# Hybrid decoder step on eight cores: low parts of the weights written over the landed weights, ten landing buffers given back by TensorE

## The chip, the cores and the metric

The kernel runs on all 8 NeuronCores of one Trainium2 chip, each core with its own tokens and the full weights. The metric is the device time of the slowest core in microseconds. Every core reads 196 MB, almost all of it weights.

## The reference, cut to what matters

One layer over 16 learned meta tokens and a prompt of 512 tokens, and over 8 sample tokens, one to a core. All in float32:

```
z  = rms_norm(h) @ w_in                     # 2048 x 4608: conv gates and value | q | k | v
ya = gate_b * conv3(gate_c * x_conv)        # gated short convolution
yb = sliding_window_attention(rope(q), rope(k), v, sinks)      # window 128, 16 heads, 4 kv heads
h  = h + concat(rms_norm(ya), rms_norm(yb)) @ w_out            # 2048 x 2048
h  = h + (silu(rms_norm(h) @ w_gate) * (rms_norm(h) @ w_up)) @ w_down    # 2048 x 5632, twice, and back
y  = rms_norm(h)                            # final gain
```

The outputs are y, the new keys and values of the window, and the last rows of the convolution's input.

## The kernel before

A core owns 64 prompt tokens, two tokens ahead of them for the convolution, and one sample token: a block of 67 (BLK). For keys and values alone it also computes a window of 128 earlier tokens.

The weights come as 184 units of 1 MB: four k-tiles (UK) of 128 rows by 512 columns, in the order in which they are used. Units 0 to 3 are keys and values, 4 to 11 queries, 12 to 35 the convolution's columns, 36 to 51 w_out, 52 to 139 gate and up in 11 rounds of 8 units, 140 to 183 w_down. The activations are the stationary side of every matmul and the weights the moving side, 512 columns at a time.

Each float32 product is made of three matmuls in the type float32r: high part of the activation by high part of the weight, high by low, low by high (lines 418, 419, 420). So each unit passes four stages:

- **SP** (line 376 on) walks over all units and issues the load of unit n into `raw[:, n % RAW]`, with RAW = 6 buffers. From unit 6 on it first waits at lines 379 and 380 until the low parts of unit n-6 are made, by DVE (`lo_made`) and by POOL (`lo_pool`). Between the units it issues x_t (units 0 to 3), five small loads after unit 4, and x_blk after unit 12.
- **ScalarE** (`hi`, lines 633 and 637) rounds raw to `w_hi[:, n % SPLIT]`, SPLIT = 4 buffers, once the unit has landed and TensorE is done with unit n-4 (`unit_done`).
- **VectorE** (`lo`, lines 849 and 854) and **GpSimd** (`lo`, line 1128) subtract: `w_lo = raw - w_hi`, VectorE the first 1664 of the 2048 columns, GpSimd the last 384, again into 4 buffers.
- **TensorE** (`unit`, from line 402) waits for both low parts and runs 12 matmuls a unit (24 in units 0 to 3, which have two outputs), and counts `unit_done` up by one.

Unit 0 and the last nine units (FINE) are loaded and split in four parts each.

All other work is written into these five programs at fixed unit numbers, as `if n == ...`. VectorE makes the rotated keys and values after its low part of unit 7, the queries after 10 and 14, the maxima and probabilities of attention after 21 to 27. ScalarE has the exponentials after 23 to 25. GpSimd convolves after units 27 and 37. TensorE has the scores after unit 19, transposes and the values after 20 to 34. An engine does these in the order of its program, so a low part behind such a step waits for it.

Of the kernel before, what the change touches and what calls it, by code (L numbers as in the profile page):

```python
# [22 lines left out]
F32 = mybir.dt.float32  # L23
F32R = mybir.dt.float32r
# [5 lines left out]
P = 128  # L30
# [35 lines left out]
UNIT = UK * CHUNK  # L66
ROW = UNIT + 128
KV_DIM = N_KV * HEAD
RAW = 6
SPLIT = 4  # L70
AHEAD = SPLIT - 1
N_POOL = 384
N_DVE = UNIT - N_POOL
# [42 lines left out]
def fine_before(n):  # L116

    return sum(f < n for f in FINE)


def hi_parts(n, k=UK - 1):

    return n + (UK - 1) * fine_before(n) + (k + 1 if n in FINE else 1)


def lo_parts(n, k=UK - 1):

    return n + (UK - 2) * fine_before(n) + ((1, 1, 2, 3)[k] if n in FINE else 1)


class Semaphores:

    def __init__(self, sem):

        self.xt_in = [sem(f"xt_in{i}") for i in range(KT // UK)]
        self.x_blk_in = sem("x_blk_in")
        self.raw_in = [sem(f"raw_in{i}") for i in range(RAW)]
        self.part_in = {n: [sem(f"part_in{n}_{k}") for k in range(UK)] for n in FINE}
# [97 lines left out]
def build(nc, t):  # L236

    ctx = ExitStack()
    with ctx:
        def sb(name, shape, dt=F32, c=ctx):  # L240
            return c.enter_context(nc.sbuf_tensor(name, shape, dt))

        raw = sb("raw", [P, RAW, UNIT])
        w_hi = sb("w_hi", [P, SPLIT, UNIT], F32R)
        w_lo = sb("w_lo", [P, SPLIT, UNIT], F32R)
        par = sb("par", [P, N_PAR])
        tab = sb("tab", [P, N_TAB])
        ident = sb("ident", [P, P])
# [86 lines left out]
        s = Semaphores(lambda name: ctx.enter_context(nc.semaphore(name)))  # L335
        block = ctx.enter_context(nc.Block())

        def unit_src(n):
            if n < U_OUT:
                return t["w_in"][n, :, 0:UNIT]  # L340
            if n < U_FF:
                return t["w_out"][n - U_OUT, :, 0:UNIT]
            if n < U_DOWN:
                return t["w_ff"][n - U_FF, :, 0:UNIT]
            return t["w_down"][n - U_DOWN, :, 0:UNIT]
# [4 lines left out]
        def k_part(k):  # L350
            return slice(CHUNK * k, CHUNK * k + CHUNK)
# [8 lines left out]
        def store(engine, cols):  # L360

            engine.dma_start(t["y"][0:OWN, cols], y[O0:SMP, cols]).then_inc(s.y_stored, 16)
            engine.dma_start(t["y"][OWN:OWN + 1, cols], y[SMP:BLK, cols]).then_inc(s.y_stored, 16)
# [6 lines left out]
        @block.sync  # L370
        def _(sp):

            for n in range(U_END):
                if n < KT // UK:

                    four = slice(UK * n, UK * n + UK)
                    sp.dma_start(x_t[:, four, :], t["x_t"][:, four, :]).then_inc(s.xt_in[n], 16)
                if n >= RAW:
                    sp.wait_ge(s.lo_made, lo_parts(n - RAW))
                    sp.wait_ge(s.lo_pool, n - RAW + 1)  # L380
                if n in FINE:
                    for k in range(UK):
                        sp.dma_start(raw[:, n % RAW, k_part(k)], unit_src(n)[:, k_part(k)]).then_inc(s.part_in[n][k], 16)  # L383
                else:
                    sp.dma_start(raw[:, n % RAW, :], unit_src(n)).then_inc(s.raw_in[n % RAW], 16)
                if n == KT // UK:
                    sp.dma_start(tab[:, :], t["tab"]).then_inc(s.tab_in, 16)
                    sp.dma_start(ident[:, :], t["ident"]).then_inc(s.ident_in, 16)
                    sp.dma_start(kc[:, :, 0:WINDOW], t["kc"]).then_inc(s.kc_in, 16)
                    sp.dma_start(vc[:, :], t["vc"]).then_inc(s.vc_in, 16)  # L390
                    sp.dma_start(state[:, :, :], t["state"]).then_inc(s.state_in, 16)
                if n == X_ORDER:
                    sp.dma_start(x_blk[0:OWN, :], t["x_blk"][0:OWN, :]).then_inc(s.x_blk_in, 16)
                    sp.dma_start(x_blk[OWN:BLK, :], t["x_blk"][OWN:BLK, :]).then_inc(s.x_blk_in, 16)

            sp.wait_ge(s.y_made, 1)
            store(sp, Y_DVE)
            sp.wait_ge(s.y_stored, 4 * 16)

        @block.tensor  # L400
        def _(pe):
            mm = nc.tensor.matmul

            def unit(n, outs, a_hi, a_lo, k0, first, last, ready=None):

                for k in range(UK):
                    if ready:
                        pe.wait_ge(ready, k0 + k + 1)
                    if n in FINE:
                        pe.wait_ge(*((s.lo_pool, n + 1) if k == POOL_TILE else (s.lo_made, lo_parts(n, k))))  # L410
                    elif k == 0:
                        pe.wait_ge(s.lo_made, lo_parts(n))
                    elif k == N_DVE // CHUNK:
                        pe.wait_ge(s.lo_pool, n + 1)
                    w = [part[:, n % SPLIT, k_part(k)] for part in (w_hi, w_lo)]
                    for out, cols in outs:
                        hi, lo = a_hi[:, k0 + k, cols], a_lo[:, k0 + k, cols]
                        mm(out, hi, w[0], start=first and k == 0, stop=False)  # L418
                        mm(out, hi, w[1], start=False, stop=False)  # L419
                        done = mm(out, lo, w[0], start=False, stop=last and k == UK - 1)  # L420
                done.then_inc(s.unit_done, 1)
# [103 lines left out]
            for n in range(U_OUT):  # L525
# [11 lines left out]
                if n == U_C + 4 * UK:  # L537
                    pe.wait_ge(s.u_placed, 2)
                unit(n, outs, x_hi, x_lo, UK * q, q == 0, q == UK - 1, ready=s.x_lo if c == 0 else None)
                if n == 4:  # L540
                    sum_squares()
# [22 lines left out]
            for c in range(N_OUT):  # L564
                for q in range(UK):
                    n = U_OUT + UK * c + q
# [24 lines left out]
            for r in range(FF_ROUNDS):  # L591
                for m in range(2 * UK):
                    n = U_FF + 2 * UK * r + m
                    if m % UK == 0 and r == 0:
                        pe.wait_ge(s.h1_made, 2 * 2 + 2)
                    if m % UK == 0 and r == 1:
                        pe.wait_ge(s.h1_made, 2 * 3 + 2)
                    if m == 0 and r >= 2:
                        pe.wait_ge(s.f_made, r - 1)
                    q = m % UK  # L600
                    unit(n, [(ff_ps[r][m // UK], all_cols)], hn2_hi, hn2_lo, UK * q, q == 0, q == UK - 1,
                         ready=s.hn2_lo if n < U_FF + UK else None)
                    if n == U_FF:
                        turn_h1(3)
                    if r and m == 1:
                        turn_f(r - 1)


            for c in range(N_OUT):
                for q in range(D_UNITS):  # L610
                    n = U_DOWN + D_UNITS * c + q
# [221 lines left out]
        def _(dve):  # L833
# [6 lines left out]
            def lo(n):  # L840

                if n in FINE:
                    for k in range(UK):
                        if n == 0:
                            x_low(k)
                        if k == POOL_TILE:
                            continue
                        dve.wait_ge(s.hi_made, hi_parts(n, k))
                        dve.tensor_tensor(w_lo[:, n % SPLIT, k_part(k)], raw[:, n % RAW, k_part(k)],  # L849
                                          w_hi[:, n % SPLIT, k_part(k)].bitcast(F32), ALU.subtract  # L850
                                          ).then_inc(s.lo_made, 1)
                    return
                dve.wait_ge(s.hi_made, hi_parts(n))
                dve.tensor_tensor(w_lo[:, n % SPLIT, 0:N_DVE], raw[:, n % RAW, 0:N_DVE],  # L854
                                  w_hi[:, n % SPLIT, 0:N_DVE].bitcast(F32), ALU.subtract).then_inc(s.lo_made, 1)

            def x_low(k):

                dve.wait_ge(s.x_hi, k + 1)
                dve.scalar_tensor_tensor(out=x_lo[:, k, :], in0=x_t[:, k, :], scalar=gain(G1, k),  # L860
                                         in1=x_hi[:, k, :].bitcast(F32), op0=ALU.mult, op1=ALU.subtract
                                         ).then_inc(s.x_lo, 1)
# [172 lines left out]
            for n in range(U_END):  # L1035
                if 0 < n < KT // UK:
                    for k in range(UK * n, UK * n + UK):
                        x_low(k)
                lo(n)
                if n == KT // UK:  # L1040
                    dve.wait_ge(s.x_squared, KT // UK)
# [69 lines left out]
        def _(pool):  # L1111
# [12 lines left out]
            def lo(n):  # L1124

                cols = k_part(POOL_TILE) if n in FINE else slice(N_DVE, UNIT)
                pool.wait_ge(s.hi_made, hi_parts(n, POOL_TILE))
                pool.tensor_tensor(w_lo[:, n % SPLIT, cols], raw[:, n % RAW, cols],  # L1128
                                   w_hi[:, n % SPLIT, cols].bitcast(F32), ALU.subtract).then_inc(s.lo_pool, 1)

            def convolve(h):
# [169 lines left out]
```

## Time and profile before

| | us |
|---|---|
| median of three timed runs | 634.7 (634.13 to 635.64) |
| the profiled execution | 632.79 |
| its span on core 4, the slowest | 631.2 |
| its spans over the eight cores | 624.7 to 631.2 |
| TensorE busy, core 4 | 599.3 |
| GpSimd busy | 492.5 |
| VectorE busy | 444.5 |
| ScalarE busy | 401.6 |
| mean granted TensorE clock, core 4 | 0.851 of full |
| DMA | 197.92 MB, 314 GB/s over the span |

All rows below are of core 4. Matmuls overlap in the profile: one takes about 0.43 us from its start to its modelled end, while the next starts after 0.26 us, so their rate is read from the starts. The time of GpSimd's subtraction contains time in which it stands beside VectorE's: alone it takes 1.0 us, beside it 2.7 us.

### The profile page before, as it was taken

Reading aid. Unit: us, or ns where it says so; the run is one execution under the profiler, and the core shown is the slowest. Engines: PE = TensorE matmul, PEld = TensorE weight load, DVE = VectorE, ACT = ScalarE, POOL = GpSimd, SP = SyncE. Lnnn points to the kernel's source line nnn. Section 1 sums busy time; section 2 is a strip of 40 time slices with the busy share of each in tenths; the row PEclk is TensorE's granted clock in tenths of the full one; section 3 lists DMA queues with packets and bytes.
Section 4 is the critical chain, followed back from the end, with each engine's and each line's share of the span. In section 5 each row is a group of like instructions: output and inputs, shape, how many; then the busy total and the mean of one; then the engine's idle time right before and its main releaser. Section 6 shows DMA issues by size and latency. Waiting matters only on the chain.

```text
span 631.2 us, 8046 instructions; the slowest of 8 cores (624.7 to 631.2 us)
## 1 busy us (share of the span) xinstructions
PE 599.3 (95%) x2450; PEld 360.7 (57%) x2450; DVE 444.5 (70%) x361; ACT 401.6 (64%) x358; POOL 492.5 (78%) x219
## 2 busy tenths in 40 slices
PE   3998998899799999999999999999999999999993
PEld 2665564466456656656656566566565655555552
DVE  4999869969598876666666666666666666665981
ACT  4665569575687776666566666665666666666762
POOL 2767675967899887888988888888888888988740
PEclk9989998898988888888888888888888888888897
DMA  8999999898699999999999999999999999999931
GB/s 235 335 338 300 333 328 352 308 303 278 216 290 343 346 322 343 342 340 344 347 342 331 339 345 344 344 338 338 340 338 335 333 334 337 335 337 323 310 121 34
DMA packets 33044, 197.92 MB, mean 314 GB/s; under 512 B 4012, under 2 KB 4678, under 8 KB 10596
## 3 DMA queue, kind: packets, MB, share of 16 engines
q1 hardware_dynamic: 32408, 195.93, 92.5%
q0 software_dynamic: 368, 1.23, 0.6%
q8 instruction: 21, 0.34, 0.3%
q10 hardware_dynamic: 226, 0.24, 0.2%
q14 instruction: 21, 0.17, 0.1%
HBM read 196.17 MB, written 1.21 MB: 313 GB/s over the span
## 4 chain that ended last, share of the span: by engine, by line
PE 83%; DMA 4%; POOL 4%; ACT 3%; DVE 3%; issue 2%; SPq 0%; DVEq 0%; ACTq 0%; POOLq 0%
PE bank L418 27%; PE bank L419 27%; PE bank L420 27%; DMA raw<-w_in_in 4%; POOL taps L1142 2%; ACT w_hi L637 2%; DVE w_lo L854 2%; POOL w_lo L1128 1%; PE bank L426 1%; DVE rot L883 1%; ACT score L700 1%; POOL squares L1153 0%; ACT L646 0%; SPq L383 0%; POOL taps L1148 0%
## 5 line engine op out<-in xcount | busy, mean ns | idle before, releaser
L1128 POOL TENSOR_TENSOR w_lo<-raw,w_hi 128x384 fp32r<-128x384 f32 (+1 forms) x184 | 459.0, 2502 | 117.4 <-ACT w_hi L637 97.4
L854 DVE TENSOR_TENSOR w_lo<-raw,w_hi 128x1664 fp32r<-128x1664 f32 x174 | 342.1, 1975 | 151.7 <-ACT w_hi L637 151.1
L637 ACT ACTIVATE w_hi<-raw 128x2048 fp32r<-128x2048 f32 x174 | 332.1, 1915 | 146.0 <-PE bank L420 89.7
L418 PE MATMUL bank<-w_hi,hn_hi 128*67 128x512 f32 x352 | 152.2, 432 | 0.0
L420 PE MATMUL bank<-w_hi,hn_lo 128*67 128x512 f32 x352 | 151.9, 431 | 0.0
L419 PE MATMUL bank<-w_lo,hn_hi 128*67 128x512 f32 x352 | 151.8, 431 | 0.0
L418 PE MATMUL bank<-w_hi,x_hi 128*67 128x512 f32 (+1 forms) x160 | 67.8, 424 | 19.0 <-DVE w_lo L849 10.2
L420 PEld LDWEIGHTS bank<-w_hi,hn_lo 128*67 128x67 f32 x352 | 54.7, 155 | 37.2
L419 PEld LDWEIGHTS bank<-w_lo,hn_hi 128*67 128x67 f32 x352 | 54.8, 156 | 36.1
L418 PEld LDWEIGHTS bank<-w_hi,hn_hi 128*67 128x67 f32 x352 | 54.7, 156 | 36.1
L418 PE MATMUL bank<-w_hi,f_hi 128*67 128x512 f32 x176 | 75.1, 427 | 0.0
L419 PE MATMUL bank<-w_lo,f_hi 128*67 128x512 f32 x176 | 75.1, 426 | 0.0
L420 PE MATMUL bank<-w_hi,f_lo 128*67 128x512 f32 x176 | 75.1, 426 | 0.0
L419 PE MATMUL bank<-w_lo,x_hi 128*67 128x512 f32 (+1 forms) x160 | 66.9, 418 | 0.0
L420 PE MATMUL bank<-w_hi,x_lo 128*67 128x512 f32 (+1 forms) x160 | 66.9, 418 | 0.0
L418 PEld LDWEIGHTS bank<-w_hi,x_hi 128*67 128x67 f32 (+1 forms) x160 | 24.7, 154 | 36.7 <-issue 24.0
L420 PEld LDWEIGHTS bank<-w_hi,f_lo 128*67 128x67 f32 x176 | 26.9, 153 | 18.4
L418 PEld LDWEIGHTS bank<-w_hi,f_hi 128*67 128x67 f32 x176 | 27.0, 153 | 18.3
L419 PEld LDWEIGHTS bank<-w_lo,f_hi 128*67 128x67 f32 x176 | 27.0, 153 | 18.3
L420 PEld LDWEIGHTS bank<-w_hi,x_lo 128*67 128x67 f32 (+1 forms) x160 | 24.7, 154 | 15.5 <-issue 1.0
L419 PEld LDWEIGHTS bank<-w_lo,x_hi 128*67 128x67 f32 (+1 forms) x160 | 24.8, 155 | 13.6 <-issue 0.8
L418 PE MATMUL bank<-w_hi,mo_hi 128*67 128x512 f32 x64 | 27.1, 423 | 3.0 <-DVE w_lo L854 1.5
(147 smaller groups left out, 347.3 us busy)
## 6 DMA issues: line engine op xcount, KB each, us to landing
raw<-w_ff_in SPq DMA_DIRECT2D x88, 1024.0 KB, 12.8
raw<-w_in_in SPq DMA_DIRECT2D x35, 1024.0 KB, 13.8
raw<-w_down_in SPq DMA_DIRECT2D x35, 1024.0 KB, 8.4
raw<-w_out_in SPq DMA_DIRECT2D x16, 1024.0 KB, 7.6
raw<-w_down_in SPq DMA_DIRECT2D x36, 256.0 KB, 7.5
x_t<-x_t_in SPq DMA_DIRECT2D x4, 390.0 KB, 9.9
raw<-w_in_in SPq DMA_DIRECT2D x4, 256.0 KB, 7.0
g_fin<-g_fin_in POOLq DMA_DIRECT2D x1, 536.0 KB, 11.0
```

Of the source, the lines that this page charges most:

```text
L418: mm(out, hi, w[0], start=first and k == 0, stop=False)
L419: mm(out, hi, w[1], start=False, stop=False)
L420: done = mm(out, lo, w[0], start=False, stop=last and k == UK - 1)
L426: done = pe.transpose(o, src[0:rows, P * i:P * i + P], ident[0:rows, 0:rows])
L637: act.activation(w_hi[:, n % SPLIT, :], raw[:, n % RAW, :], ACT.Copy).then_inc(s.hi_made, 1)
L700: act.activation(e, e, ACT.Exp, bias=stat[:, 1, c:c + 1], accum_out=stat[:, 2, c:c + 1]).then_inc(s.exp_made, 1)
L854: dve.tensor_tensor(w_lo[:, n % SPLIT, 0:N_DVE], raw[:, n % RAW, 0:N_DVE], w_hi[:, n % SPLIT, 0:N_DVE].bitcast(F32), ALU.subtract).then_in ...
L883: dve.scalar_tensor_tensor(out=rot[0:rows, i, 0:n, :], in0=x[a], scalar=rstd[0:rows, col:col + 1], in1=turn, op0=ALU.mult, op1=ALU.mult).t ...
L1128: pool.tensor_tensor(w_lo[:, n % SPLIT, cols], raw[:, n % RAW, cols], w_hi[:, n % SPLIT, cols].bitcast(F32), ALU.subtract).then_inc(s.lo_p ...
L1142: pool.tensor_tensor(taps[:, tap, :, :], u[:, four, tap:tap + BLK], w, ALU.mult).then_inc(s.pool_step, step.up())
```

## The change

- `raw` and `w_lo` now lie in the same memory: ten buffers of 1 MB (RAW = 10) where there were six and four. The low part is written over the landed data from which it is made. `w_hi` keeps its four buffers; the sum is 14 buffers before and after.
- SP waits for one thing where it waited for two: load n is issued once TensorE has done unit n-10.
- The indices of `w_lo` follow RAW in place of SPLIT on VectorE, GpSimd and TensorE. No instruction is added, removed or moved on these, nor on ScalarE.

```
-RAW = 6
+RAW = 10
 SPLIT = 4
...
-        raw = sb("raw", [P, RAW, UNIT])
+        with ExitStack() as landing:
+            raw = sb("raw", [P, RAW, UNIT], F32, landing)
+        w_lo = sb("w_lo", [P, RAW, UNIT], F32R)
         w_hi = sb("w_hi", [P, SPLIT, UNIT], F32R)
-        w_lo = sb("w_lo", [P, SPLIT, UNIT], F32R)
...
                 if n >= RAW:
-                    sp.wait_ge(s.lo_made, lo_parts(n - RAW))
-                    sp.wait_ge(s.lo_pool, n - RAW + 1)
+                    sp.wait_ge(s.unit_done, n - RAW + 1)
...
-                    w = [part[:, n % SPLIT, k_part(k)] for part in (w_hi, w_lo)]
+                    w = [w_hi[:, n % SPLIT, k_part(k)], w_lo[:, n % RAW, k_part(k)]]
...
-                        dve.tensor_tensor(w_lo[:, n % SPLIT, k_part(k)], raw[:, n % RAW, k_part(k)],
+                        dve.tensor_tensor(w_lo[:, n % RAW, k_part(k)], raw[:, n % RAW, k_part(k)],
...
-                dve.tensor_tensor(w_lo[:, n % SPLIT, 0:N_DVE], raw[:, n % RAW, 0:N_DVE],
+                dve.tensor_tensor(w_lo[:, n % RAW, 0:N_DVE], raw[:, n % RAW, 0:N_DVE],
...
-                pool.tensor_tensor(w_lo[:, n % SPLIT, cols], raw[:, n % RAW, cols],
+                pool.tensor_tensor(w_lo[:, n % RAW, cols], raw[:, n % RAW, cols],
```

The only engine whose rows change is SP. Its program from the last small load to the first loads of w_ff, before (-) and after (+); w_in, w_out and w_ff are the weights of units 0 to 35, 36 to 51 and 52 to 139:

```order
 L391 DMA state<-state_in 128x16
-L385 DMA raw<-w_in_in 128x2048
-L385 DMA raw<-w_in_in 128x2048 [waits lo_made,lo_pool] x7
+L385 DMA raw<-w_in_in 128x2048 x5
+L385 DMA raw<-w_in_in 128x2048 [waits unit_done] x3
 L393 DMA x_blk<-x_blk_in 64x2048
 L394 DMA x_blk<-x_blk_in 3x2048
-L385 DMA raw<-w_in_in 128x2048 [waits lo_made,lo_pool] x23
-L385 DMA raw<-w_out_in 128x2048 [waits lo_made,lo_pool] x16
-L385 DMA raw<-w_ff_in 128x2048 [waits lo_made,lo_pool] x88
```

Units 5 to 9 are now issued without a wait, where only unit 5 was; the order of the loads is the same.

## Rows read from the trace of the kernel before

**Rows 1.** The page: span, busy us with share and instructions, chain by engine.

```profile
span 631.2 us, 8046 instructions; the slowest of 8 cores (624.7 to 631.2 us)
...
PE 599.3 (95%) x2450; PEld 360.7 (57%) x2450; DVE 444.5 (70%) x361; ACT 401.6 (64%) x358; POOL 492.5 (78%) x219
...
PE 83%; DMA 4%; POOL 4%; ACT 3%; DVE 3%; issue 2%; SPq 0%; DVEq 0%; ACTq 0%; POOLq 0%
```

**Rows 2.** Stretches: us, busy of PE, PEld, DVE, ACT, POOL (x), PEclk, DMA share, GB/s.

```profile
20.00:40.00 20.00, 20.00 (x82) 13.69 (x80) 19.75 (x13) 11.68 (x10) 14.41 (x8) 0.89 1.00 337
40.00:60.00 20.00, 17.51 (x80) 10.49 (x79) 18.89 (x29) 11.73 (x11) 14.09 (x7) 0.97 1.00 296
60.00:120.00 60.00, 55.71 (x245) 32.49 (x243) 50.40 (x54) 43.33 (x54) 42.73 (x27) 0.91 1.00 342
120.00:180.00 60.00, 55.28 (x280) 33.88 (x280) 44.83 (x43) 38.91 (x46) 47.53 (x26) 0.92 0.84 265
172.00:590.00 418.00, 418.00 (x1649) 250.08 (x1648) 281.58 (x190) 273.89 (x191) 361.44 (x136) 0.82 0.99 336
```

**Rows 3.** Timeline of PE at 430 us: start us, us, engine, line, operation.

```profile
431.75 0.43 PE L418 MATMUL bank<-w_hi,hn_hi 128*67 128x512 f32 x1
...
432.80 0.43 PE L419 MATMUL bank<-w_lo,hn_hi 128*67 128x512 f32 x1
```

**Rows 4.** Waits in 172 to 600 us: total us, times, longest us.

```profile
ACT w_hi L637 <- PE bank L420: 88.9, 80, 1.5
...
ACT w_hi L637 <- DMA raw<-w_ff_in: 20.2, 18, 2.0
```

**Rows 5.** Waits of PE over the whole program.

```profile
PE bank L418 <- DVE w_lo L854: 10.3, 10, 2.3
```

**Rows 6.** Waits in 20 to 100 us.

```profile
ACT w_hi L637 <- DMA raw<-w_in_in: 30.1, 21, 4.3
...
DVE w_lo L854 <- ACT w_hi L637: 8.1, 9, 2.1
```

**Rows 7.** Waits in 100 to 172 us, the longest of ACT.

```profile
ACT mo_hi L652 <- DVE yc L925: 6.7, 1, 6.7
...
ACT pt_win L713 <- PE bank L477: 5.4, 1, 5.4
```

**Rows 8.** Instructions that touch raw: count, duration ns min/median/max, first and last start.

```profile
L1128 POOL TENSOR_TENSOR w_lo<-raw,w_hi x184: 999/2723/6616, 10.3 to 611.8; 128x384 fp32r<-128x384 f32 x174, 128x512 fp32r<-128x512 f32 x10
L637 ACT ACTIVATE w_hi<-raw x174: 1893/1917/1933, 15.0 to 582.7; 128x2048 fp32r<-128x2048 f32 x174
L854 DVE TENSOR_TENSOR w_lo<-raw,w_hi x174: 1856/1893/3171, 17.0 to 584.7; 128x1664 fp32r<-128x1664 f32 x174
...
L385 SPq DMA_DIRECT2D raw<-w_in_in x35: 327/328/6618, 4.3 to 124.1; - x35
```

**Rows 9.** Waits of the SP queue over the whole program.

```profile
SPq L379 <- DVE w_lo L854: 343.0, 166, 6.4
```

**Rows 10.** The page, DMA issues: count, KB each, us from issue to landing.

```profile
raw<-w_in_in SPq DMA_DIRECT2D x35, 1024.0 KB, 13.8
```

**Rows 11.** Timeline of PE where it had idled [idle before <-releaser].

```profile
73.19 0.46 PE L418 MATMUL bank<-w_hi,x_hi 128*67 128x512 f32 x1 [0.83 <-DVE w_lo L854]
...
100.94 0.46 PE L418 MATMUL bank<-w_hi,x_hi 128*67 128x512 f32 x1 [1.14 <-DVE w_lo L854]
```

**Rows 12.** Timeline of DVE ahead of these two gaps.

```profile
65.89 2.03 DVE L854 TENSOR_TENSOR w_lo<-raw,w_hi 128x1664 fp32r<-128x1664 f32 x1 [0.59 <-ACT w_hi L637]
...
90.05 1.89 DVE L854 TENSOR_TENSOR w_lo<-raw,w_hi 128x1664 fp32r<-128x1664 f32 x1 [1.81 <-ACT w_hi L637]
...
98.91 1.88 DVE L854 TENSOR_TENSOR w_lo<-raw,w_hi 128x1664 fp32r<-128x1664 f32 x1
```

**Rows 13.** Groups of DVE by form: busy us, mean ns, idle before.

```profile
L986 DVE TENSOR_TENSOR score<-score,stat 128x384 f32<-128x384 f32 x4 | 3.8, 1000 | 0.2
...
L1108 DVE TENSOR_SCALAR x_blk<-x_blk,rstd 67x1280 f32<-67x1280 f32 x1 | 0.9, 882 | 0.1
```

## The prediction

> **The yardstick.** The three timed runs have the median 634.7 us (634.13 to 635.64). The profiled execution took 632.79 us, of which the trace of the slowest core spans 631.2 [rows 1]; it is 1.9 us below the median. I work out differences inside the trace and set them against the median. A measurement of this kernel can tell about 0.2%, 1.27 us, from no change, so "same" is 633.4 to 636.0 us.
>
> **What bounds the kernel now.** I read the page first for who is busy, then the stretches, then what TensorE waited for, and only then the landings, since landings are what the change touches.
>
> The page gives TensorE 599.3 us of 631.2 and a chain that is 83% PE and 4% DMA [rows 1]. The stretches split this average in two. From 172 to 590 us TensorE is busy in 418.00 of 418.00 us [rows 2]. Its matmuls start every 0.263 us there (431.75 to 432.80 is four steps, 1.05 us) [rows 3], at a mean granted clock of 0.82 of the upper level, 2.4 GHz. A unit is 12 matmuls, so 3.15 us, and nothing that feeds TensorE shortens a part in which it never stops. ScalarE's waits in 172 to 600 us say the same from the feeding side: 80 times, 88.9 us in all, it waited for TensorE to free a w_hi buffer, and only 18 times, 20.2 us, for a unit of w_ff to land [rows 4]. Even those cost nothing: up to three split units stand between ScalarE and TensorE, and TensorE shows no idle time.
>
> So only the first 172 us can move. Over the whole program TensorE's matmuls waited ten times for a long subtraction of DVE, 10.3 us [rows 5]. In 20 to 100 us ScalarE waited 21 times, 30.1 us, for w_in to land [rows 6]; this is the only place where landings could be on the path. In 100 to 172 us its long waits are for the convolution's product, 6.7 us, and for transposed probabilities, 5.4 us [rows 7], none for a landing.
>
> **Part 1: the buffer is given back by TensorE, ten in place of six.** Before, unit m is requested once the low part of m-6 is made, which follows the high part of m-6, which waits until TensorE is done with m-10. After, it is requested as soon as TensorE is done with m-10. So, with TensorE's times kept, a request never comes later. It comes earlier by one high part, 1.917 us, and one low part, 2.723 us on POOL beside DVE's 1.893 [rows 8], together 4.6 us, and by more where DVE or POOL sit in other work. SP's waits, 343.0 us of them on DVE [rows 9], become waits on TensorE. Behind them SP has the later loads, x_blk and the last stores; these move with it and none comes later.
>
> Does an earlier request land earlier? The share of the DMA engines says no: 1.00, 1.00 and 1.00 in the stretches from 20 to 120 us [rows 2]. There is always a packet in work. A w_in unit takes 13.8 us from issue to landing [rows 10], and at 337 GB/s one takes 1.0486/0.337 = 3.1 us, so over four stand in line. A request that joins a line which never runs dry lands when the line gets to it. At the start the line is even full: one of SP's issues of w_in takes 6.618 us where the median is 0.328 [rows 8]. Units 6 to 9, which need no wait any more, should meet the same. Share is rounded to 0.01, so what could be missing is 0.5 us in the 100 us. Taken: landings up to 120 us move by 0 to 0.5 us.
>
> From 120 to 180 us the share is 0.84 [rows 2], because SP waits for DVE and POOL, which sit in attention and convolution. Here the change does bring landings forward, by at most 0.16x60 = 9.6 us of DMA time, three units. But up to 172 us no long wait is for a landing [rows 7], and from 172 us on TensorE is full [rows 2]. The three units of lead are worth 0 us: the engine that bounds the rest doesn't see them. If that cover were gone, with TensorE faster than 3.1 us a unit, the lead would last three units and save up to 9.6 us; nothing here makes it so. ScalarE's 20.2 us on w_ff should mostly go, also for 0 us; what is late next is TensorE's `unit_done`.
>
> **What a landing could be worth in 20 to 100 us.** Two of TensorE's gaps hang on landings. At 73.19 us it had idled 0.83 us for DVE, at 100.94 us 1.14 us [rows 11]. Ahead of the first DVE had idled 0.59 us until 65.89 for a high part, with the query rotation still to do. Ahead of the second it had idled 1.81 us until 90.05, with the sample's maximum, a low part and the first maxima to do until its low part at 98.91 [rows 12]. A landing earlier by x shortens each gap by at most x; together 0.83+1.14 = 2.0 us. Gaps before 60 us hang on DVE itself, busy 19.75+18.89 of 40 us [rows 2], and no landing helps there. With landings 0 to 0.5 us earlier I take 0.2 us.
>
> **Part 2: the low part is written over the landed data.** 174 subtractions of 1664 columns on DVE and as many of 384 on POOL, the same operands; only the address of the output changes. No row shows this one in place. The nearest rows in place on DVE: score<-score with a broadcast operand, 1.000 us for 384 columns, 2.6 ns a column; x_blk<-x_blk, 0.882 us for 1280 columns, 0.7 ns a column [rows 13]. The subtraction has 1.893/1664 = 1.14 ns [rows 8]. So the bounds are -0.4 and +1.5 ns a column. I take 0: the long row in place is the nearest in width and shows no penalty, and the slow one is short and differs in its broadcast. What hides a small cost: from 172 us on DVE and POOL need 2.723 us of the 3.15 us of a unit, so 0.43 us more per unit is covered. Before 60 us DVE is full, and ten subtractions lie on the path: each 0.1 us costs 1 us there, and a gain counts likewise.
>
> **Part 3: buffers.** w_hi keeps four, so ScalarE still runs at most three units ahead of TensorE; only the lead of landed data grows. 0 us.
>
> **Sum.** On 634.7: -0.2 (part 1 before 100 us) + 0 (100 to 172) + 0 (172 to the end) + 0 (part 2) = 634.5 us.
>
> **Rivals.**
> A: the deeper line moves more bytes, and the two gaps close. Against it: share 1.00 with four units in line. For it: at that same share the rate is 296, 337 or 342 GB/s [rows 2], so a full share is no fixed rate, and a longer line could even out a slow stretch. If 40 to 60 us ran at 337, its 5.9 MB would take 17.6 us: landings 2.4 us earlier, both gaps gone, 634.7-2.0 = 632.7 us. If the 8.1 us for which DVE waited on high parts in 20 to 100 us [rows 6] gave another 1 us, 631.7.
> The Trainium skill (HBM Reference, Specifications) puts the share of a core whose pair streams too at about 358 GB/s. No stretch of rows 2 reaches it; by that figure, as an estimate, 20 to 100 us would shrink by some 6 us of DMA time, and the outcome would be rival A.
> B, slower: writing in place costs time on DVE. Place: 20 to 60 us, where it is full, and 90 to 121 us. From 0.13 us a subtraction on it is measurable (ten units, 1.3 us); 0.2 us gives 2 us there and about 1.5 us over some eight units in the second place, 638.2 us; beyond 0.43 us the whole rest follows at 128 times the excess. For it: the broadcast row. Against: the row of 1280 columns.
> C: the change doesn't do what it says, since the queue and not the buffers holds the requests throughout. Then the share in 120 to 180 us stays near 0.84 and the time is 634.7: inside the forecast.
> D: a shift of small things. Other arrivals in 120 to 172 us change whether DVE or POOL goes first and where the granted clock, 0.92 there against 0.82 later [rows 2], falls. 0.03 of clock over 50 us is 1.6 us, with either sign.
>
> **How the numbers follow.** The forecast with C: 0.62, its own range 633.5 to 635.8. A: 0.20. B: 0.07. D beyond 1.27 us: 0.04 faster, 0.07 slower. So faster 0.24, same 0.62, slower 0.14. Leaving out about 0.1 at each end, the range goes into the middle of A, 632.4, and to D's far side, 636.4 us.
>
> **What would show it.** Right: DMA share near 1.00 until some 170 us instead of 0.84; ScalarE's waits on w_ff nearly gone, those on w_in in 20 to 100 us at 25 us or more; SP's waits all on TensorE; medians of 1.893 us on DVE and 2.723 us on POOL; TensorE full from about 172 us. Wrong: w_in waits well under 25 us and more GB/s in 40 to 100 us (A); a DVE median above 2.0 us (B); TensorE's full stretch beginning over 1.3 us earlier or later, or matmuls at another spacing than 0.263 us.

## The result, and the profile after

The changed kernel took 629.21 us (median of five runs, 626.18 to 629.91), the kernel before beside it 634.13 us (five runs, 632.45 to 635.64): ratio 0.9899, 95% interval 0.987 to 0.9929. Timed again by turns with the kernel before on one chip (e5_after), it was 620.48 against 631.63 us, ratio 0.9847, interval 0.9808 to 0.9887. I had forecast 634.5 us and no change, with 632.4 us as the low end. The change is a gain of 1.0 to 1.5%, outside my range. In some runs a die or both have a lower granted clock and a time longer by some per cent; the ratios and their intervals leave these runs out.

The profiled execution of the changed kernel took 627.16 us; its slowest core is core 2. The lines of its page that answer to [rows 1], with the granted clock in 40 slices:

```profile
span 625.6 us, 7864 instructions; the slowest of 8 cores (618.2 to 625.6 us)
...
PE 559.6 (89%) x2450; PEld 324.7 (52%) x2450; DVE 454.4 (73%) x361; ACT 401.2 (64%) x358; POOL 476.4 (76%) x219
...
PEclk9898999999899999999999999999999999999988
...
PE 37%; DMA 36%; DVE 11%; ACT 6%; issue 6%; POOL 1%; SPq 0%; DVEq 0%; ACTq 0%; POOLq 0%
```

The kernel is bound by something else than before. [Rows 1] had a chain of 83% PE and 4% DMA; now it is 37% PE and 36% DMA, and the granted clock is near its upper level in all slices but a few.

The stretches that answer to [rows 2] (us, busy of PE, PEld, DVE, ACT, POOL, granted clock, DMA share, GB/s):

```profile
20.00:40.00 20.00, 20.00 (x81) 13.65 (x81) 20.00 (x13) 11.65 (x10) 14.82 (x9) 0.92 0.99 330
40.00:60.00 20.00, 15.72 (x67) 9.32 (x66) 19.06 (x27) 10.38 (x11) 8.34 (x6) 0.91 0.99 306
60.00:120.00 60.00, 56.55 (x256) 33.27 (x255) 53.97 (x56) 44.06 (x53) 38.21 (x26) 0.97 1.00 333
120.00:180.00 60.00, 54.75 (x290) 33.65 (x289) 48.51 (x44) 40.11 (x48) 48.04 (x27) 0.97 0.99 331
172.00:590.00 418.00, 391.75 (x1692) 222.09 (x1690) 293.34 (x199) 279.28 (x204) 354.95 (x137) 1.00 1.00 334
```

Three readings. Up to 120 us little has changed for DMA: share 0.99 to 1.00, and 330, 306 and 333 GB/s where [rows 2] had 337, 296 and 342. From 120 to 180 us it moves 331 GB/s where it had moved 265, which is 66 x 60 us = 4.0 MB, nearly four units. And from 172 to 590 us TensorE is busy for 391.75 us of 418, at a clock of 1.00 where it had been full at 0.82.

The matmuls of one stretch, against the 0.263 us between two starts in [rows 3] (timeline of PE):

```profile
431.74 0.39 PE L418 MATMUL bank<-w_hi,hn_hi 128*67 128x512 f32 x1
...
432.66 0.40 PE L419 MATMUL bank<-w_lo,hn_hi 128*67 128x512 f32 x1
```

Four steps take 0.92 us, 0.23 us each, so 2.8 us a unit. What ScalarE waited for in 172 to 600 us, against [rows 4], and what TensorE did (total us, times, longest):

```profile
ACT w_hi L637 <- DMA raw<-w_ff_in: 81.2, 73, 2.1
...
ACT w_hi L637 <- DMA raw<-w_down_in: 40.2, 34, 1.8
...
PE bank L418 <- DVE w_lo L854: 14.1, 33, 1.3
...
ACT w_hi L637 <- PE bank L420: 5.7, 7, 2.0
```

[Rows 4] had 80 waits for TensorE and 18 for a landing of w_ff. Now it is 7 for TensorE and 73 + 34 = 107 for landings, 81.2 + 40.2 = 121.4 us. One place of it, in the timeline of ACT:

```profile
426.62 1.92 ACT L637 ACTIVATE w_hi<-raw 128x2048 fp32r<-128x2048 f32 x1 [1.50 <-DMA raw<-w_ff_in]
429.59 1.92 ACT L637 ACTIVATE w_hi<-raw 128x2048 fp32r<-128x2048 f32 x1 [1.06 <-DMA raw<-w_ff_in]
```

The waits of SP against [rows 9], of ScalarE on w_in in 20 to 100 us against [rows 6], and the landing time of the page against [rows 10]:

```profile
SPq L380 <- PE bank L420: 462.3, 165, 8.1
```

```profile
ACT w_hi L637 <- DMA raw<-w_in_in: 22.0, 17, 3.3
```

```profile
raw<-w_in_in SPq DMA_DIRECT2D x35, 1024.0 KB, 20.9
```

For its loads SP waits for TensorE alone, as the diff says. A unit of w_in is 20.9 us in line where it was 13.8, so the line is deeper by some two units.

The instructions on raw, against [rows 8]:

```profile
L1128 POOL TENSOR_TENSOR w_lo<-raw,w_hi x184: 995/2720/7757, 10.7 to 606.3; 128x384 fp32r<-128x384 f32 x174, 128x512 fp32r<-128x512 f32 x10
...
L854 DVE TENSOR_TENSOR w_lo<-raw,w_hi x174: 1869/1893/4606, 17.7 to 577.1; 128x1664 fp32r<-128x1664 f32 x174
...
L385 SPq DMA_DIRECT2D raw<-w_in_in x35: 327/328/5892, 3.9 to 114.7; - x35
```

The medians are those of before to 3 ns. Writing in place costs nothing that these rows show.

### The profile page after: what moved, and what is told of

The parts are those of the page before. It is cut to its first block, busy times and chain, and to the rows that moved or that the text cites. A ratio compares the mean times of both kernels' runs of the same rounds, so it can differ in the third digit from the quotient of the medians.

```text
span 625.6 us, 7864 instructions; the slowest of 8 cores (618.2 to 625.6 us)
## 1 busy us (share of the span) xinstructions
PE 559.6 (89%) x2450; PEld 324.7 (52%) x2450; DVE 454.4 (73%) x361; ACT 401.2 (64%) x358; POOL 476.4 (76%) x219
## 4 chain that ended last, share of the span: by engine, by line
PE 37%; DMA 36%; DVE 11%; ACT 6%; issue 6%; POOL 1%; SPq 0%; DVEq 0%; ACTq 0%; POOLq 0%
DMA raw<-w_ff_in 19%; DMA raw<-w_down_in 15%; PE bank L418 12%; PE bank L419 12%; PE bank L420 12%; DVE w_lo L854 6%; ACT w_hi L637 4%; DMA raw<-w_in_in 2%; POOL w_lo L1128 1%; DVE mo_lo L872 1%; DVE w_lo L849 1%; DVE rot L883 1%; PE bank L426 1%; DVE h L1027 0%; ACT mo_hi L652 0%
## 5 line engine op out<-in xcount | busy, mean ns | idle before, releaser
L1128 POOL TENSOR_TENSOR w_lo<-raw,w_hi 128x384 fp32r<-128x384 f32 (+1 forms) x184 | 445.5, 2431 | 126.9 <-ACT w_hi L637 108.6
L854 DVE TENSOR_TENSOR w_lo<-raw,w_hi 128x1664 fp32r<-128x1664 f32 x174 | 353.2, 2043 | 136.4 <-ACT w_hi L637 135.4
L637 ACT ACTIVATE w_hi<-raw 128x2048 fp32r<-128x2048 f32 x174 | 332.4, 1916 | 154.6 <-DMA raw<-w_ff_in 81.2
L418 PE MATMUL bank<-w_hi,hn_hi 128*67 128x512 f32 x352 | 139.3, 396 | 6.4 <-DVE w_lo L854 5.8
L419 PE MATMUL bank<-w_lo,hn_hi 128*67 128x512 f32 x352 | 138.5, 394 | 0.0
L420 PE MATMUL bank<-w_hi,hn_lo 128*67 128x512 f32 x352 | 138.3, 393 | 0.0
L418 PEld LDWEIGHTS bank<-w_hi,hn_hi 128*67 128x67 f32 x352 | 48.3, 137 | 48.9 <-issue 19.4
L420 PE MATMUL bank<-w_hi,f_lo 128*67 128x512 f32 x176 | 70.1, 398 | 0.0
L420 PEld LDWEIGHTS bank<-w_hi,hn_lo 128*67 128x67 f32 x352 | 48.3, 137 | 32.9
L419 PEld LDWEIGHTS bank<-w_lo,hn_hi 128*67 128x67 f32 x352 | 48.3, 137 | 28.7
L849 DVE TENSOR_TENSOR w_lo<-raw,w_hi 128x512 fp32r<-128x512 f32 x30 | 25.7, 907 | 5.0 <-ACT w_hi L633 4.9
## 6 DMA issues: line engine op xcount, KB each, us to landing
raw<-w_ff_in SPq DMA_DIRECT2D x88, 1024.0 KB, 23.5
raw<-w_in_in SPq DMA_DIRECT2D x35, 1024.0 KB, 20.9
raw<-w_out_in SPq DMA_DIRECT2D x16, 1024.0 KB, 13.8
```

Of the source, the lines that this page charges most:

```text
L637: act.activation(w_hi[:, n % SPLIT, :], raw[:, n % RAW, :], ACT.Copy).then_inc(s.hi_made, 1)
L849: dve.tensor_tensor(w_lo[:, n % RAW, k_part(k)], raw[:, n % RAW, k_part(k)], w_hi[:, n % SPLIT, k_part(k)].bitcast(F32), ALU.subtract).the ...
L854: dve.tensor_tensor(w_lo[:, n % RAW, 0:N_DVE], raw[:, n % RAW, 0:N_DVE], w_hi[:, n % SPLIT, 0:N_DVE].bitcast(F32), ALU.subtract).then_inc( ...
L1128: pool.tensor_tensor(w_lo[:, n % RAW, cols], raw[:, n % RAW, cols], w_hi[:, n % SPLIT, cols].bitcast(F32), ALU.subtract).then_inc(s.lo_poo ...
```

## The experiments

**1. Is the clock the kernel's own?** No edit: the kernel before, once more.

> The kernel before, unchanged, once more, for its granted clock on the same chip as the runs beside it. If the clock of the changed kernel (0.98) belongs to the chip or the hour, this run has 0.98 too, and a time of 629 us. If it belongs to the kernel, this run has 0.85 to 0.87 and 634 us again.

It took 631.56 us (ratio 1.0031 to the same kernel beside it, interval 0.9993 to 1.007). In 6 of its 10 runs every core had a clock above 0.97, with a median of 630.6 us; of the 31 runs beside it, 19, with 629.5. Its profiled run fell at the other end, clock 0.81 to 0.84 on all cores, 645.21 us. So the granted clock differs from run to run of one kernel, and the 0.82 of [rows 2] was one draw. What a mean of 0.85 costs is not cleanly shown: the execution in [rows 1] took 632.79 us at 0.85, but runs of this kernel in which every core was above 0.97 have medians of 629.5, 627.8 and 633.6 us on the three chips used here. So a time is compared only with the kernel before on the same chip. Both theories had tied the clock to either chip or kernel; it belongs to neither alone.

**2. The old request times in the new memory.** SP waits in addition for the low parts of unit n-6:

```
                 if n >= RAW:
                     sp.wait_ge(s.unit_done, n - RAW + 1)
+                if n >= 6:
+                    sp.wait_ge(s.lo_made, lo_parts(n - 6))
+                    sp.wait_ge(s.lo_pool, n - 6 + 1)
```

> The changed kernel, in which SP waits in addition for the low parts of unit n-6, so that every request leaves when it did before; memory, in-place writing and all other engines are those of the changed kernel. Theory of the line (the gain is the 9.6 us of DMA time between 120 and 180 us): DMA share in 120 to 180 us back near 0.84, the time back at 634 us, within 1.5. Theory of the clock (the gain is a higher granted clock that comes with the layout or the chip, whatever the requests do): the time stays at 629 us with a clock near 0.98.

629.48 us against 630.88 of the kernel before beside it, ratio 0.9992, interval 0.9968 to 1.0016. Its stretches 120 to 180 and 172 to 560 us:

```profile
120.00:180.00 60.00, 54.37 (x286) 33.07 (x285) 48.12 (x43) 40.06 (x48) 47.64 (x27) 0.97 0.85 271
172.00:560.00 388.00, 361.99 (x1560) 205.18 (x1559) 261.36 (x178) 255.60 (x177) 332.49 (x127) 1.00 0.99 337
```

The clock is 1.00 after 172 us and yet nothing is gained; the share in 120 to 180 us is back at 0.85. The 629 us are what the theory of the clock had expected, but the kernel before takes 631 us on this chip as well, so the ratio is what counts, and it shows no gain. In-place writing, the memory and the clock are out. The gain is in when the requests leave. One thing is missing from this comparison: the changed kernel with its ten buffers was not run on this chip. With eight it gained 0.5% here (experiment 4), with ten 1.5% on another chip (experiment 3).

**3. The changed kernel again, on one chip with the kernel before.** No edit.

> The changed kernel against the one before, on one chip, run by turns. In the trace of the changed kernel TensorE has its full clock and idles, and from unit 66 on every high part starts 0.08 us after its landing; so landings set the pace. Theory of the line: the requests that leave earlier between 120 and 180 us bring unit 51 down some 7 us earlier than with the old request times (e2_hold has it at 190 to 193 us, the changed kernel at 183 to 186), and what remains at the end is 3 to 4 us: ratio 0.993 to 0.995, also among runs in which all cores have a clock above 0.97. Theory of the clock: no difference among such runs, ratio above 0.998 there.

Ratio 0.9847. Among runs with all cores above 0.97 it is 617.98 (one run) against 627.77 us (three), the same distance. Its stretches:

```profile
120.00:180.00 60.00, 54.45 (x288) 33.41 (x287) 48.49 (x43) 40.13 (x48) 48.03 (x27) 0.97 0.97 331
172.00:560.00 388.00, 370.22 (x1613) 212.48 (x1612) 279.25 (x183) 263.82 (x182) 337.73 (x131) 1.00 0.99 339
```

The gain, 9.8 to 11.2 us, is larger than the 3 to 4 us expected. Its share of 0.97 and 331 GB/s in 120 to 180 us repeat what the first profile had. Against the 271 GB/s of the old request times this is 3.6 MB, and at 336 GB/s these take 10.7 us, an estimate that fits the gain. Why the first comparison gave only 4.9 us is open: the clocks of the kernel before are on record for one of its runs there, and two of the five runs of the changed kernel had cores at 0.94 or less.

**4. Six and eight buffers.** One number each: `RAW = 6`, `RAW = 8`.

> The changed kernel with six shared buffers in place of ten. Request n leaves when TensorE is done with n-6, four units or 12.6 us later than with ten. Theory of the line: issue to landing takes 3.1 us a unit in line, the split 5 us; six units of 3.15 us are 18.9 us, so the line still holds three to four units, but attention empties it: 640 us or more. Theory of the clock: TensorE idles more, the clock is at 0.98 and the time about 632.

> The changed kernel with eight shared buffers. Theory of the line: between the two, 629 to 633 us, DMA share in 120 to 180 us about 0.9. Theory of the clock: equal to ten buffers, 629 us.

Six: 632.89 us, ratio 1.0049 (1.0023 to 1.0075). Eight: 626.91 us, ratio 0.9950 (0.9921 to 0.9979). Both beside the same 630.88 us. Six were expected at 640 us or more and cost 2 to 3 us. Their stretches, six first (20 to 40, 40 to 60, 120 to 180 us), then eight (120 to 180 us):

```profile
20.00:40.00 20.00, 20.00 (x77) 13.62 (x77) 20.00 (x13) 11.69 (x10) 14.79 (x9) 0.87 0.95 318
40.00:60.00 20.00, 16.42 (x67) 9.63 (x66) 19.13 (x26) 9.17 (x8) 10.92 (x6) 0.83 0.96 276
120.00:180.00 60.00, 54.49 (x282) 33.45 (x281) 46.92 (x42) 39.03 (x46) 46.50 (x28) 0.94 0.84 273
```

```profile
120.00:180.00 60.00, 54.35 (x294) 33.42 (x292) 49.72 (x45) 40.33 (x48) 49.10 (x29) 1.00 0.92 297
```

With six the line is short of requests from the start (0.95 and 0.96), which the kernel before never was, but the loss is 4 to 5% of these stretches; I had taken "attention empties it" for far more. The MB moved in 120 to 180 us put the versions in the order of their ratios: 265 to 273 GB/s (before, old request times, six) with 0.999 to 1.005, 297 (eight) with 0.995, 331 (ten, on another chip) with 0.985. Within the first group six is the slowest; it had also moved less before 60 us.

**5. TensorE as the bound.** Three matmuls a unit more in both kernels; the output is off by a product that is added twice for three of four k-tiles:

```
                         mm(out, hi, w[1], start=False, stop=False)
+                        if k:
+                            mm(out, hi, w[1], start=False, stop=False)
```

> The kernel before with 15 matmuls a unit in place of 12: the product of high activation by low weight is added twice for three of four k-tiles, so the output is off by that. TensorE then needs 15 x 0.232 = 3.48 us a unit at the full clock, more than a landing's 3.13 us. Theory of my prediction, in the case for which it was made (TensorE bounds): 670 us or more, and e8 within 1.3 us of it. Rival, that earlier requests help whatever bounds: e8 3 us or more below this.

> The changed kernel with the same 15 matmuls a unit as e7 (output off in the same way). If TensorE bounds from 172 us on, the lead of landed data is worth nothing: the same time as e7 within 1.3 us. If the lead is worth something whatever bounds: 3 us or more below e7.

Before with 15 took 691.31 us (690.99 to 691.54), on the same chip as e5. After with 15 took 691.40, 692.41 and 693.35 us in three runs, and 708.12 in a fourth, in which two cores had a clock of 0.952. The medians of three and four, 692.41 and 691.31 us, differ by 1.1 us, and not in favour of the ten buffers. The stretches 120 to 180 and 172 to 630 us, of before with 15 matmuls, then of after with 15:

```profile
120.00:180.00 60.00, 58.41 (x303) 36.02 (x302) 44.56 (x42) 36.53 (x45) 44.61 (x28) 1.00 0.80 258
172.00:630.00 458.00, 457.21 (x2040) 273.87 (x2039) 277.50 (x190) 273.68 (x189) 360.63 (x135) 1.00 0.92 305
```

```profile
120.00:180.00 60.00, 58.39 (x303) 35.95 (x302) 44.34 (x44) 37.35 (x45) 44.60 (x29) 1.00 0.82 270
172.00:630.00 458.00, 457.19 (x2040) 273.83 (x2039) 277.48 (x190) 273.64 (x192) 360.56 (x136) 1.00 0.92 301
```

TensorE is busy 457.2 of 458 us in both. In 20 to 120 us DMA moved 333 GB/s in after and 309 in before, 2.4 MB, and in 120 to 180 us 0.7 MB more. So a lead of 3.1 MB came, and it is worth nothing, as the prediction had argued for the kernel as it is. TensorE is the bound here by more work at the full clock; a run of both kernels with 12 matmuls and a clock near 0.82 throughout, the case of [rows 2], is not on record.

**6. TensorE out of the way.** Four matmuls a unit less in both kernels; the output lacks the product of high activation and low weight, and the low parts are still made:

```
-                        mm(out, hi, w[1], start=False, stop=False)
```

> The kernel before with 8 matmuls a unit in place of 12: the product of high activation by low weight is left out, so the output lacks that part; the low parts are still made. TensorE then needs 8 x 0.232 = 1.9 us a unit, far less than a landing. If landings set the pace of the kernel before at full clock, the time hardly moves: within 1% of the kernel before beside it. If TensorE set it, a third of the 418 us after 172 us goes.

> The changed kernel with the same 8 matmuls a unit as e9. Theory of the line: what the earlier requests give stays, 3 to 10 us below e9, with little clock in it since TensorE has idle time in every unit. Theory of the clock: equal to e9 within 1.3 us.

Before with 8 matmuls: 629.22 us, 0.9918 of the unchanged kernel beside it (633.96 us; interval 0.9887 to 0.9948). A third of all matmuls taken away gives 0.8%. After with 8: 620.87 us, 0.9785 (0.9739 to 0.983), so 8.35 us below before with 8. The stretches, before and then after:

```profile
120.00:180.00 60.00, 44.78 (x224) 27.78 (x223) 50.39 (x43) 40.38 (x48) 44.81 (x27) 0.86 0.93 292
172.00:560.00 388.00, 268.94 (x1059) 140.53 (x1057) 259.31 (x177) 252.99 (x176) 328.14 (x125) 0.95 1.00 334
```

```profile
120.00:180.00 60.00, 45.03 (x222) 27.85 (x221) 49.90 (x44) 38.81 (x46) 44.41 (x28) 0.83 0.99 331
172.00:560.00 388.00, 268.02 (x1089) 138.26 (x1090) 267.70 (x180) 257.56 (x179) 338.45 (x129) 0.98 1.00 335
```

TensorE is busy 269 and 268 of 388 us, DMA's share is 1.00 in both. Landings set the pace of the kernel before too, and with 12 matmuls at the full clock nearly so: e2_hold, with the old request times, has TensorE busy 362 of 388 us at a share of 0.99. The difference between the two kernels is again in 120 to 180 us: 292 and 331 GB/s, 2.3 MB.

**7. The end.** In the changed kernel TensorE meets a long wait for GpSimd in the last units. First DVE's timeline at 585 us, then POOL's, then PE's, in the first profile of the changed kernel:

```profile
585.23 7.91 DVE L849 TENSOR_TENSOR w_lo<-raw,w_hi 128x512 fp32r<-128x512 f32 x13
```

```profile
586.50 12.35 POOL L1128 TENSOR_TENSOR w_lo<-raw,w_hi 128x512 fp32r<-128x512 f32 x4 [3.20 <-ACT w_hi L633]
```

```profile
589.30 0.39 PE L420 MATMUL bank<-w_hi,f_lo 128*67 128x512 f32 x1
594.40 0.67 PE L418 MATMUL bank<-w_hi,f_hi 128*67 128x512 f32 x1 [4.71 <-POOL w_lo L1128]
```

DVE makes 13 quarter low parts in 7.91 us without a gap, until 593.14 us. POOL's four, 1.3 us each when alone, take 12.35 us. The first of them by itself (count, duration in ns, start):

```profile
L1128 POOL TENSOR_TENSOR w_lo<-raw,w_hi x1: 7757/7757/7757, 586.5 to 586.5; 128x512 fp32r<-128x512 f32 x1
```

It lasts as long as DVE's burst and ends 1.1 us after it, at 594.26 us; TensorE idles 4.71 us for it. The stretches around it show what follows (columns as above):

```profile
588.00:594.00 6.00, 1.69 (x8) 0.75 (x6) 5.84 (x10) 5.82 (x11) 6.00 (x1) 0.94 0.97 315
594.00:600.00 6.00, 5.60 (x14) 3.11 (x15) 3.12 (x3) 1.36 (x3) 4.92 (x5) 0.50 0.77 265
600.00:606.00 6.00, 6.00 (x27) 3.59 (x26) 4.40 (x7) 4.05 (x8) 2.52 (x2) 1.00 0.05 17
```

After this gap the granted clock is 0.50 for 6 us, the lower level, 1.2 GHz, and 14 matmuls take the time of 24. The Trainium skill (SBUF — State Buffer, Who interferes with whom) says that a VectorE instruction with two SBUF inputs contends with a GpSimd instruction that reads SBUF, and that the contention for their shared ports is an exclusive lock. The row above agrees: one subtraction of 1.3 us takes 7.76 us, through the whole of DVE's burst.

The burst does not come from the ten buffers. In the profile of the kernel before, TensorE was full at a clock of 0.81 and its one wait on POOL was 1.2 us, on other cores up to 2.4 us. With the old request times and the full clock (e2_hold), and in the kernel before with 8 matmuls (e9), the wait is there (total us, times, longest):

```profile
PE bank L422 <- POOL w_lo L1132: 3.5, 2, 2.9
```

```profile
PE bank L418 <- POOL w_lo L1127: 5.3, 2, 4.3
```

Over the eight cores the longest wait is 1.1 to 2.9 us in e2_hold and 2.3 to 4.7 us in the first profile of the changed kernel. So it appears where TensorE is ahead of landings, though not in each such run (e10's longest is 1.0 us), and it is somewhat longer with ten buffers. What gathers the subtractions into a burst was not tested.

The edit lets DVE make all four quarters of the last nine units:

```
-                        if k == POOL_TILE:
+                        if n == 0 and k == POOL_TILE:
                             continue
...
-                lo(n)
+                if n == 0 or n not in FINE:
+                    lo(n)
```

with the counts in `lo_parts` and TensorE's wait to match.

> The changed kernel, in which DVE makes all four low parts of the last nine units, so that GpSimd has no part of them. In the changed kernel TensorE stands 4.7 us at unit 177 for GpSimd, whose part ends at 594.26 us only after DVE's row of 13 short subtractions. Theory of the line with a lock at the end: this wait goes, 2 to 4 us less than the changed kernel. Rival: the last landing (602.6 us) and what follows it set the end anyway, within 1 us of the changed kernel.

615.35 us, ratio 0.9760 (0.9718 to 0.9802), and 5.1 us below the changed kernel on the same chip (620.48). The waits of TensorE on POOL, e5_after first:

```profile
PE bank L418 <- POOL w_lo L1128: 5.3, 2, 4.7
```

```profile
PE bank L419 <- POOL w_lo L1129: 0.6, 1, 0.6
```

The wait of 4.7 us is gone, and with it the stretch of lower clock behind it: from 570 to 600 us the clock stays at 1.00. This is the best of the versions, better than both kernels.

Two more on the end, on a third chip beside e9 and e10. Eight buffers with DVE's end, `RAW = 8`:

> e6 (DVE makes all low parts of the last nine units) with eight shared buffers in place of ten. Eight buffers alone gave 0.995 of the kernel before on one chip, ten alone 0.985 on another, so their order is open. If two more buffers matter: 1 to 4 us above e6's 0.976. If not: 0.976 again.

626.91 us, 0.9885 (0.9833 to 0.9937), above e6's interval. It was expected 1 to 4 us above e6's ratio and is 8 us above; as the chips differ, this makes it likely and does not show that two buffers matter with this end too. And the last three units in four parts in place of nine:

```
-FINE = (0, *range(LAST - 8, U_END))
+FINE = (0, *range(LAST - 2, U_END))
```

> The changed kernel, in which only the last three units come and are split in four parts (before: the last nine). If the wait of 4.7 us at unit 177 comes from the burst of short subtractions on DVE, whole units remove it as well: 2 to 5 us below the changed kernel, ratio 0.978 to 0.982 where the changed kernel has 0.985. If whole units land too late for TensorE there, no gain.

623.82 us, 0.9835 (0.9792 to 0.9878). The long wait on POOL is gone from its profile (0.6 us), yet the interval overlaps that of e5_after (0.9808 to 0.9887), on another chip. So whether whole units at the end help stays open.

## Why the prediction was wrong, point by point

**"Nothing that feeds TensorE shortens a part in which it never stops": the step that failed.** The row was right, its standing was not. TensorE at a clock of 0.82 needs 3.15 us a unit. Landings at 336 GB/s [rows 2] come every 1.0486/336 = 3.12 us. Two bounds lay 1% apart, and the one in front depended on a clock that differs from run to run: 0.81 to 0.84 in one run of e1 and above 0.97 in six of its ten. At a clock of 1.00 TensorE needs 2.8 us (the rows after) and landings are the bound. I had both numbers, and priced the lead only at TensorE's 3.15. My own sentence for the other case, that a TensorE faster than 3.1 us a unit would save up to 9.6 us, was the true case. "Nothing here makes it so" was wrong: a mean of 0.82 beside 0.97 in 40 to 60 us in the same [rows 2] should have been priced at both.

**"The three units of lead are worth 0 us": mis-sized.** The lead itself came as worked out: 4.0 MB more in 120 to 180 us, nearly four units for the three forecast. Its worth is 4.9 us in the first comparison, 11.2 in e5 against the median beside it, 8.35 between e9 and e10. At 334 GB/s 4.0 MB take 12 us, so e5 comes near the whole lead and the first comparison to less than half of it, which stays open. Only with TensorE as the bound, e7 and e8, is it nothing.

**"A request that joins a line which never runs dry lands when the line gets to it": right.** Up to 120 us the rates are those of before. ScalarE's waits on w_in in 20 to 100 us are 17 and 22.0 us, for 21 and 30.1 us; I had written 25 us or more, so that size missed somewhat, on another core.

**Part 2, in place at no cost: right.** Median 1.893 us on DVE and 2.720 on POOL, and e2_hold at 0.9992.

**Part 3, w_hi at four: a missing term at the end.** Where TensorE is ahead of landings, the low parts at the end can come in bursts, and DVE shuts POOL out. This end costs the changed kernel 5.1 us (e6 beside e5). Only part of it is new: the old request times have a longest wait of 2.9 us in place of 4.7. No part of my sum had it.

**The rivals.** A had the right sign by the wrong way: more bytes before 100 us. They did not come; the bytes came after 120 us. The figure of about 358 GB/s per core that the Trainium skill gives (HBM Reference, Specifications) was not reached over the long stretches: those of 388 and 418 us in this document have 334 to 339 GB/s at a share of 0.99 or 1.00, with eight cores at work. B and C did not occur. D, the clock, I had given 1.6 us and called a shift of small things. It was the condition under which the whole sum held.

**What would show it.** Of the signs, the share near 1.00 until 170 us and SP's waits came. "ScalarE's waits on w_ff nearly gone" came out the other way round, 81.2 us for 20.2, and this one row is enough to see that the bound had changed. TensorE was not full from 172 us on, and its matmuls were 0.23 us apart; another spacing than 0.263 us was on my list of the signs of being wrong.

## What to carry to other kernels

When one engine is at 100% and DMA at 99%, write down the time of one unit on each before calling one the bound, and price the edit on both sides of a near tie. A mean granted clock below 1 belongs to the run that was profiled, so work out TensorE's unit at the upper level as well. A lead of loaded data that cannot pay while TensorE bounds pays when landings do, here up to its whole length; and engines that are ahead of landings may gather their work into bursts in which VectorE shuts GpSimd out.

## What was not expected of the hardware

- The clock did not follow TensorE's load. With 15 matmuls a unit, busy 457 of 458 us, all cores had 0.993 to 0.997 in their profiles (e7, e8). With 12 the same kernel had 0.81 to 0.84 in one run and 0.98 in others (e1). In the profile of the kernel before TensorE was busy without a gap too, and had 0.81. No run here says why. The row (columns as above):

```profile
420.00:450.00 30.00, 30.00 (x119) 17.98 (x118) 18.22 (x12) 19.27 (x13) 24.73 (x11) 0.81 0.99 338
```

- A mean below 1 can have another origin. With 8 matmuls, busy 269 of 388 us, the cores had 0.87 to 0.95 (e9, e10), and part of this is time at 0.50, the lower level, behind idle time. One place of it on e10's slowest core: TensorE had been at 1.00, idled 5.67 us until 152.62 us, and was then at 0.50, with a matmul started every 0.43 us in place of 0.23:

```profile
147.00:150.00 3.00, 0.00 (x0) 0.00 (x0) 3.00 (x5) 3.00 (x4) 2.82 (x5) 1.00 1.04 336
152.00:156.00 4.00, 3.38 (x8) 1.90 (x9) 4.00 (x5) 0.00 (x0) 3.84 (x5) 0.50 1.00 328
```

- Landings of this kernel keep 3.1 us a unit whether some four or seven units stand in line. A unit of w_ff takes 12.8 us from issue to landing before and 23.5 us after, at 336 GB/s [rows 2] and 334 GB/s. A deeper line fills gaps, it does not go faster.

```profile
raw<-w_ff_in SPq DMA_DIRECT2D x88, 1024.0 KB, 12.8
```

```profile
raw<-w_ff_in SPq DMA_DIRECT2D x88, 1024.0 KB, 23.5
```

- A gap of 4.71 us at the end cost TensorE another 2.4 us or so, an estimate: 14 matmuls at 0.40 us in place of 0.23.
